# Four of the sample's state updates in the y_b stage, none in the z_b stage

## The diff under test

The tables that say after which column group c of a stage an update is made are changed. Updates 11 and 12 stood in the z_b stage (after c = 1 and 5), 13 and 14 in y_b (after 1 and 5). Now 11, 12, 13 and 14 stand in y_b, after c = 1, 3, 5 and 7. TensorE and VectorE both read these tables; the order of the SyncE queue is not touched, nor is update 15 (g_a, after c = 3).

```diff
-S_GB, S_ZB, S_WB, S_GA = {3: 10}, {1: 11, 5: 12}, {1: 13, 5: 14}, {3: 15}
+S_GB, S_ZB, S_WB, S_GA = {3: 10}, {}, {1: 11, 3: 12, 5: 13, 7: 14}, {3: 15}
```

## The computation

```python
b_last = b[:, -1]
k_dec = kc * jnp.exp(b_last[:, None] - b)
s_new = jnp.exp(b_last)[..., None] * s + jnp.einsum('bshk,bshv->bhkv', k_dec, vc)
...
cv = jax.nn.silu(layernorm(cv, g_ln, b_ln))
y_b = (cv * jax.nn.silu(z_b)) @ w_b_out
merged = jax.nn.sigmoid(g_a) * y_a + jax.nn.sigmoid(g_b) * y_b
```

## Where the time went without the edit

| what | value |
|---|---|
| time, median of 3 runs | 870.66 us (870.63 to 870.99) |
| span of the profiled execution, slowest core | 870.1 us (8 cores: 867.9 to 870.1) |
| PE busy | 835.6 us (96%) |
| DVE busy | 509.8 us (59%) |
| chain of waits | PE 89%; DVE 4%; issue 2%; DMA 2%; ACT 2% |
| DMA software queue | 63.49 MB, 47.6% of 16 engines |
| DMA hardware queue | 50.35 MB, 20.1% of 16 engines |

### One profiled run, no edit

The page is one execution under the profiler, slowest core; times in us unless marked ns, Lnnn a source line. Parts: engine busy times, 40 slices in busy tenths (PEclk is TensorE's granted clock), DMA queues, the critical chain, the costliest instruction groups (busy, mean ns, idle before and its releaser), DMA issues.

```text
span 870.1 us, 17040 instructions; the slowest of 8 cores (867.9 to 870.1 us)
## 1 busy us (share of the span) xinstructions
PE 835.6 (96%) x5832; PEld 479.5 (55%) x5832; DVE 509.8 (59%) x839; ACT 403.2 (46%) x820; POOL 219.9 (25%) x366
## 2 busy tenths in 40 slices
PE   4899999999999999999999999999999899999995
PEld 1345666777765666665544455456665444444542
DVE  3759503667637643665588683276783775326568
ACT  2456433566658505342357644346675740220243
POOL 2400104556320201210166001155542000010045
PEclk9989999999999999999999999999999999999998
DMA  8966462676567699967544969776779469984004
GB/s 211 190 96 97 72 95 28 114 112 110 101 98 123 97 206 176 223 151 161 101 121 142 172 160 187 187 144 100 125 122 171 92 165 188 197 151 101 1 33 161
DMA packets 52151, 114.91 MB, mean 132 GB/s; under 512 B 26002, under 2 KB 30226, under 8 KB 45923
## 3 DMA queue, kind: packets, MB, share of 16 engines
q0 software_dynamic: 17872, 63.49, 47.6%
q1 hardware_dynamic: 34196, 50.35, 20.1%
HBM read 145.96 MB, written 19.65 MB: 190 GB/s over the span
## 4 chain that ended last, share of the span: by engine, by line
PE 89%; DVE 4%; issue 2%; DMA 2%; ACT 2%; POOL 0%; DVEq 0%; ACTq 0%; POOLq 0%
PE ps L322 49%; PE ps L345 19%; PE ps L333 6%; PE ps L425 4%; PE pst L372 2%; DMA slab<-wslab 2%; PE ps L723 2%; PE ps L576 1%; PE ps L450 1%; PE ps L595 1%; PE ps L596 1%; DMA xa<-x_p 1%; DVE S0f L1051 0%; PE ps L354 0%; PE ps L626 0%
## 5 line engine op out<-in xcount | busy, mean ns | idle before, releaser
L322 PE MATMUL ps<-hA,slab 128*128 128x384 bf16 (+1 forms) x1344 | 211.5, 317 | 2.1 <-ACT zr L924 1.4
L322 PE MATMUL ps<-hB,slab 128*128 128x512 bf16 x896 | 198.6, 379 | 2.5 <-DVE S0f L1051 2.5
L322 PEld LDWEIGHTS ps<-hA,slab 128*128 128x128 bf16 x1344 | 129.9, 98 | 76.7 <-issue 3.8
L322 PEld LDWEIGHTS ps<-hB,slab 128*128 128x128 bf16 x896 | 87.2, 98 | 103.1 <-issue 3.8
L1319 POOL DMA_DIRECT2D slab<-wslab x48 | 28.8, 601 | 314.5 <-PE ps L322 171.0
L1393 POOL DMA_DIRECT2D rep<-ur x128 | 67.2, 562 | 90.9 <-DVE ur L1151 47.5
L1149 DVE TENSOR_TENSOR ur<-sg,ps 128x384 bf16<-128x384 bf16 (+2 forms) x40 | 23.2, 581 | 83.6 <-PE ps L322 83.6
L345 PE MATMUL ps<-slab,x1T 128*128 128x512 bf16 x256 | 58.5, 379 | 0.0
L322 PE MATMUL ps<-za,slab 128*128 128x384 bf16 (+2 forms) x320 | 58.3, 342 | 0.0
L345 PE MATMUL ps<-slab,mT 128*128 128x512 bf16 x256 | 57.5, 379 | 0.2 <-DVE mT L1272 0.2
L333 PE MATMUL ps<-cv,slab 128*128 128x384 bf16 (+2 forms) x320 | 57.2, 337 | 0.0
(11 more groups left out here) (187 smaller groups left out, 1330.8 us busy)
## 6 DMA issues: line engine op xcount, KB each, us to landing
slab<-wslab POOLq DMA_DIRECT2D x48, 1024.0 KB, 13.9
xt<-x_p SPq DMA_DIRECT2D x16, 512.0 KB, 10.8
S0f<-sgla SPq DMA_DIRECT2D x16, 512.0 KB, 7.5
gss<-S0f SPq DMA_DIRECT2D x16, 512.0 KB, 4.9
y_p<-xt SPq DMA_DIRECT2D x15, 512.0 KB, 2.6
xa<-x_p SPq DMA_DIRECT2D x8, 512.0 KB, 14.7
S0b<-sgla POOLq DMA_DIRECT2D x16, 256.0 KB, 9.0
xb<-x_p SPq DMA_DIRECT2D x8, 512.0 KB, 14.4
```

The source lines that it names most:

```text
L322: ins = pe.matmul(p[:, 0:n], lhsT=sl[:, k * 512 + off:k * 512 + off + 128], rhs=src[:, k, c0:c0 + n], start=(k == 0), stop=(k == 7))
```

## Forecast, written ahead of the run

TensorE was taken to bound the kernel. Against y_a's old start, 5 us and then 4 more, less what the queue catches up, were taken as 5.5 us: 876 us, between 867.8 and 886 us 8 times in 10.

## Measured

The edit cost 1.2% of the run time.

The changed kernel took 881.49 us (median; 870.89 us before, measured beside it). The ratio is 1.0118, with a 95% interval of 1.0105 to 1.0130: about 10.3 us slower. The profiled execution's slowest core, core 7, has a span of 880.4 us, the same core of before 870.1 us.

The account below looks back on a forecast made before the run.

Parts of the forecast that it names:

- less what the queue catches up: Deduction from the 5 us and 4 us lost against the old y_a start at 753, leaving 5.5 us; not sized separately.
- The gain: z_b: the 2.5 us bank wait goes, y_b starts some 3.3 us earlier; visible gain 2.5 us.
- The mechanism: SyncE queue: state 13's and two xt loads start near 717, not 694.4 to 696, beside slab loads, about 8 us per 512 KB.
- The alternative that was named: Hardware queue gets a larger share, states 14 and 15 land by about 749 and 758: 868.2 us; chance of over 0.2% faster 0.27.
- State 13, "3 us late, absorbed": State 13's load, at 8 us per transfer, lands near 732, 3 us late, and this is absorbed.
- State 14, "TensorE, ready at 751, waits till about 758": State 14, sixth in the queue, lands by 764 at the latest; TensorE waits from 751 to about 758 for update 15's operand.
- "Again 4 us in y_a" for state 15: State 15, tenth in the queue, lands near 770; TensorE waits 4 us in y_a until it is folded and its banks free.
- "I take 5.5 us in all.": Net loss: 5 us, then 4 more, against y_a's old start at 753, less the queue's catching up, giving 876 us.

## Looking back

### Why the prediction was wrong

The prediction said 876 us, from 867.8 to 886: 5 and 4 us lost against the old start of y_a, "less what the queue catches up". The time lies in the range and on the side that was forecast, but the rise is 10.3 us where 5.3 us was forecast. The mechanism was right in the main, and the loss was undersized: the lateness of state 13's load was put at nothing and cost 4.0 us, the half clock after the waits had no term and cost 3.8 us, and the 9 us of waits were rounded down to 5.5 with no row behind it. The main cause of the outcome is that update 11 is what lets state 13's load and, behind it, two loads of xt go out. After the change they do so at 716 us, beside the slab loads, and not at 694 us on light queues; states 13 and 14 land 8.5 and 12.3 us after VectorE is ready for them, and TensorE waits 4.0 and 5.4 us and runs at half clock for a while after each wait. With the four slab loads cut to a sixteenth the kernel took 868.7 us, and with update 11 alone put back in z_b, after column group 1 as before, 870.9 us.

- **The gain.** The wait of 2.5 us in z_b was to go, and y_b to start some 3.3 us earlier. It went, and z_b became 3.5 us shorter. Right.
- **The mechanism.** The transfers that update 11 releases were to meet three slab loads, at about 8 us for each 512 KB, and VectorE was to wait for them in order. Right: the store of state 11 and the load behind it took 13.2 and 20.9 us from their issues and landed 8 us apart. The alternative that was named, that the hardware queue gets a larger share than at 720 and states 14 and 15 are in time, did not come about on the slowest cores.
- **State 13, "3 us late, absorbed".** This is the first step that failed. It was forecast to land near 732, with 8 us each for the store and the load, and landed at 736.8. The 8 us hold for the second of the pair, not for the first: from the store's issue at 715.5 the hardware queue moved nothing for 4 us beside the slabs (7 packets from 715 to 720, all after 719.5). The rows that had been read before, 13.9 and 21.5 us for a like pair at 720, would have given 737.4. The operand of update 14 is made behind update 13 on VectorE, and TensorE had been ready 4.0 us when it came. With state 13's load cut to 4 packets this wait was gone on all eight cores.
- **State 14, "TensorE, ready at 751, waits till about 758".** The wait was looked for at the wrong place. Update 14's product itself takes two of the seven banks, and five groups later TensorE needs the first of them back. That is at 750, before update 15's product, and it waited there 5.4 us, till 755.4. The load was earlier than forecast, 753.5 instead of up to 764, as no slab was moving from 750 to 760. With the two xt loads sent ahead of all this, the wait was 1.1 us.
- **"Again 4 us in y_a" for state 15.** Its load was put at "near 770" as the tenth in the queue, which 8 us each does not give (that is 796); for the gaps between slabs no figure was named. The wait did not come: the hardware queue had the engines to itself from 750 on (1.54 MB in 5 us, against 0.26 to 0.52 between 720 and 745), and state 15 was there. With update 11 in z_b after column group 5 this wait exists: 6.5 us on the slowest core.
- **The slow clock.** It had no term in the sum. The granted clock was 0.50 (1.2 GHz) for some 4 us after each of the two waits and then 1.00 again (2.4 GHz), which made the 64 matmuls 3.8 us longer. After z_b's wait of 2.5 us in the kernel before there was none of it on core 7, the slowest. On cores 1, 2 and 3 there was: the 24 matmuls behind the same wait took 7.03 us there, not 5.34, so the prediction could have read the term's size from that trace. The Trainium skill, "TensorE: Matmul & The Clock Gate", section "Part 1: The HAM clock gate", has the same two levels and says that an idle array falls to the lower; the trace agrees.
- **"I take 5.5 us in all."** The 5 + 4 us over the old start of y_a were rounded down for "what the queue catches up" with no row behind it. The sum as first reached, near 879.7 us, would have been close by luck. Its parts were not the ones that came: 14.5 us lost between y_b and y_a (waits 9.4, clock 3.8, products 0.9) against 3.5 gained.

The cores' spans spread from 872.0 to 880.4 us after the change, and two cores of that trace show how; that it is so on the others was not traced through. Core 2 had its three slab loads 2 us earlier than core 7 (704.2), and its software queue ran low before the next slab: from 733 to 740 its hardware queue moved 1.77 MB and core 7's 0.63. State 14 landed at 747.1 on core 2, at 753.5 on core 7, and the bank wait was 1.1 us on the one and 5.4 on the other. The metric is the slowest core, so it takes the worse of the two.

One rival is ruled out by runs: that four updates two column groups apart are too dense in themselves. They stood as dense with the slab loads cut, without either wait. Open: why the hardware queue's first packets come only 4 us after the issue beside slab loads; why executions with only the xt loads sent earlier reached up to 881.9 us while the traced one, with waits of 4.4 and 1.1 us, took 876.0; and a kernel that sends state 13's load and the xt loads early and still keeps z_b free of updates was not tried.

### What to carry to other kernels

An update that is cheap on its engines may be the event that starts a transfer, and the commands behind it on that queue: before moving it, list what its semaphore (the count that other engines and queues wait on) lets go and what else the DMA engines carry at the new time. Count the cost of a small transfer beside a bulk one in its packets, each at the length of one of the bulk's, and not in its bytes; add the time before its first packet; and follow a late landing through every engine that takes its work in order: the next operand, the banks held, and the matmuls at half clock that come after the wait.

### What the runs showed of the hardware

- When both have work under way, the hardware and the software DMA queue take turns packet by packet, whatever the packets hold: the software queue moved 155 packets and the hardware queue 159 in 8 us, with 1.14 and 0.07 MB. A load of 16 KB in 128 packets took 19.9 us beside slab loads, one of 512 KB in 128 packets 20.9 us, both behind a store of 13; with 4 packets of 4 KB TensorE no longer waited for it, and VectorE at most 2.9 us. The Trainium skill, "DMA: Bandwidth & Descriptors", section "Queues, rings and completion order", says that each DMA engine goes round its queues "at *packet* granularity"; the trace agrees, in the packets that the profile counts.
- The software queue moved 0.82 MB in 5 us by itself (710 to 715, core 7 after the change). From 720 to 725, beside the hardware queue, it still moved 0.65 MB, and the hardware queue 0.38; alone, from 750 to 755, the hardware queue moved 1.54. The bulk transfer loses a fifth of its rate to the small ones, and they lose three quarters of theirs.
- A transfer issued on the idle hardware queue beside slab loads moved nothing at first: no packet till 4.0 us after the issue in the changed kernel, none till 4.3 us with update 11 put back in z_b after column group 1 (issued at 725.66, none by 730). With the slabs cut to a sixteenth the first packets came within 1 us. Why is open.
- From 675 to 800 us, on all cores of these runs, waits of TensorE of 3.3 us and more were all followed by slow matmuls (the 40 after update 14's product in 9.9 to 10.5 us, not 8.80; the 24 after the bank's wait in 6.7 to 7.9, not 5.34), and waits of up to 1.9 us never. Between 2.4 and 3.2 us it went either way: in the kernel before, z_b's wait of 2.52 us was followed by them on cores 1, 2 and 3 (24 in 7.03 us) and not on the five others. This is the line of core 1 (granted clock 0.56 from 693 to 695):

```profile
690.41 7.03 PE L322 MATMUL ps<-hB,slab 128*128 128x512 bf16 x24 [2.52 <-DVE S0f L1051]
```
